# Reading the strip of relative biases into SBUF from its stored line, in place of a copy in HBM

## The chip, the cores and the metric

The kernel runs on one Trainium2 chip, as one program on 8 cores. No core waits for another: each computes the parts that all tokens share for itself and the parts of its own 64 tokens alone. The metric is the device time in microseconds of the slowest core. The profile is of one execution; times without a core are those of core 3, the slowest in it.

## The reference, cut to what matters

A hybrid decoder block: a half-step SwiGLU FFN, a mixer of two branches (a gated linear attention and a sparse attention with an indexer), a second FFN, and a final norm. The change concerns the bias that the sparse attention adds to its logits. It depends only on the distance between query and key and on the head:

```
h = h + 0.5 * swiglu(rmsnorm(h, norm_ffn1), ffn1_w_gate, ffn1_w_up, ffn1_w_down)
...
dist = qpos[None, :, None] - idx
bias = rel_bias[rel_bucket(dist)].astype(jnp.float32)
logits = logits + jnp.transpose(bias, (0, 3, 1, 2))
logits = jnp.where(valid[:, None], logits, -jnp.inf)
p = jax.nn.softmax(logits, axis=-1).astype(v.dtype)
```

There are 8 heads (AH), 528 positions (NT) and 64 own queries per core (OWN). For one head the bias of all pairs of query and key is one line of 64 + 528 = 592 numbers, of which each query takes a stretch of 528, shifted by one from that of its neighbour.

## The kernel before

**FFN1.** Every core computes it for all 528 positions. Its weights come as a stream of chunks (the list STREAM): "gate" and "up" chunks of 128x1024 numbers (512 KB), and "down" chunks of 128x384 or 128x512. The list goes in six parts: for the first two, six gate and up chunks and then eight down chunks of 192 KB. SyncE loads each chunk into one of three buffers "raw" (line 365), ScalarE rounds it to "wh" (the helper hi, line 471), GpSimd computes the rest "wl" (the helper lo, line 413), and TensorE multiplies with both (line 741). SyncE waits for wl of the chunk three earlier before it loads the next. So a late load holds up ScalarE, then GpSimd, then TensorE.

**Ring.** Between the chunks SyncE loads the first five weights of the later stages in quarters of 512 KB, one after every second chunk, into the five slots of "ring" (line 375). After FFN1 the same line loads whole weights of 2 MB, each as soon as a slot is free.

**Bias.** TensorE computes the line for 8 heads (lines 801, 802) after chunk 5, ScalarE copies it to SBUF and stores it in HBM as bias_line, 8 x 592 numbers (line 513). At chunk 9, in the first run of down chunks, ScalarE issues the copy in HBM from bias_line to bias_strip, 512 rows (head, query) of 528 numbers (line 516). The source steps by 592 from head to head, by -1 from query to query and by 1 along a row. At the end of FFN1 ScalarE issues the load of bias_strip into "strip" in SBUF, 128 partitions with four rows of 528 numbers each (line 536); two heads fill the 128 partitions. Behind it on ScalarE come a load of the function table and the square root of the second norm (lines 537 and 484). VectorE adds strip to the logits tile by tile (line 1358), after it has waited for the semaphore strip_in.

**Queues.** DMAs are issued on two queues: SyncE's, q1 in the profile, has all weights, and ScalarE's, q10, has all transfers of the bias. An engine carries out its instructions in the order in which they stand in the code; there is no scheduler.

Of the kernel before, what the change touches and what calls it, by code (L numbers as in the profile page):

```python
# [22 lines left out]
F32 = mybir.dt.float32  # L23
# [6 lines left out]
P = 128  # L30
# [3 lines left out]
NT = SEQ + META  # L34
HALF = NT // 2
OWN = SEQ // CORES
# [8 lines left out]
AH, DH = 8, 128  # L45
# [12 lines left out]
LINE = 592  # L58
# [9 lines left out]
TILES = AH * OWN // P  # L68
# [65 lines left out]
def build(nc, io):  # L134
    ctx = ExitStack()
    with ctx:
        def sem(name):
            return ctx.enter_context(nc.semaphore(name))
# [122 lines left out]
        strip = put("strip", [P, TILES, NT])  # L261
# [20 lines left out]

        pb = ctx.enter_context(nc.psum_tensor("pb", [P, 8, BANK], F32))
        bias_line = nc.dram_tensor("bias_line", (AH, LINE), F32)
        bias_strip = nc.dram_tensor("bias_strip", (AH * OWN, NT), F32)

        def wide(b):

# [39 lines left out]
        s = {n: sem(n) for n in names}  # L328
# [24 lines left out]
        def _(sp):  # L353
            def stream(g):
                kind = STREAM[g]
                if kind[0] == "down":
                    _, m, k0, n = kind
                    src, cols = io["w_down1"][m][:, k0 * P:(k0 + n) * P], n * P
                elif kind[0] in ("gate", "up"):
                    src, cols = io["w_up1"][2 * kind[1] + (kind[0] == "up")], KT * P  # L360
                else:
                    src, cols = io["w_all"][0 if kind[0] == "misc" else 1 + kind[1]], KT * P
                if g >= RAW:
                    sp.wait_ge(s["w_lo"], g - RAW + 1)
                sp.dma_start(raw[:, g % RAW, 0:cols], src).then_inc(raw_in[g % RAW], 16)
# [96 lines left out]
        def _(act):  # L462
# [3 lines left out]
            def hi(g):  # L466
                cols = STREAM[g][3] * P if STREAM[g][0] == "down" else KT * P
                act.wait_ge(raw_in[g % RAW], 16 * (g // RAW + 1))
                if g >= SPLIT:
                    act.wait_ge(s["w_used"], g - SPLIT + 1)  # L470
                act.activation(wh[:, g % SPLIT, 0:cols], raw[:, g % RAW, 0:cols], ACT.Copy).then_inc(s["w_hi"], 1)  # L471

            def gained(m, gain):
                act.activation(xh[:, m, :], hT[:, m, :], ACT.Copy, scale=vecs[:, gain + m:gain + m + 1])\
                   .then_inc(s["x_hi"], 1)

            def square(n, m):
                if n or m >= 6:
                    act.wait_ge(s["ss_acc"], n * KT + m - 1 if n else m - 5)
                act.activation(sq_of(n, m)[:, :], hT[:, m, :], ACT.Square).then_inc(s["squared"], 1)  # L480
# [22 lines left out]
            for g in range(G_MISC):  # L503
                kind = STREAM[g]
                if g:
                    hi(g + SPLIT)
                if g == 5:

                    act.wait_ge(s["line_mm"], 1)
                    act.activation(line[:, 0:BANK], pb[0:AH, 4, :], ACT.Copy).then_inc(s["line_ok"], 1)  # L510
                    act.activation(line[:, BANK:LINE], pb[0:AH, 5, 0:LINE - BANK], ACT.Copy).then_inc(s["line_ok"], 1)
                    act.wait_ge(s["line_ok"], 2)
                    act.dma_start(bias_line.ap(), line[:, :]).then_inc(s["line_st"], 16)
                if g == 9:
                    act.wait_ge(s["line_st"], 16)
                    act.dma_start(bias_strip.ap().rearrange("(h q) n -> h q n", q=OWN),
                                  bass.AP(bias_line, OWN - 1, [[LINE, AH], [-1, OWN], [1, NT]])).then_inc(s["line_st"], 16)
                if g == 12:
                    act.wait_ge(s["consts2"], 16 * CONSTS)
                    act.activation(zh[GLR, 0:GH * DK], wlr[GLR, :], ACT.Copy).then_inc(s["zh_ok"], 1)  # L520
                if kind[0] == "gate":
                    act.wait_ge(s["evac"], g + 1)
                    act.activation(sg[:, :], zg[:, :], ACT.Sigmoid).then_inc(s["sig"], 1)  # L523
                elif kind[0] == "up":
                    k = K_OF[kind[1]]
                    act.wait_ge(s["evac"], g + 1)
                    act.activation(ah[:, k, :], actf[:, :], ACT.Copy).then_inc(s["act_hi"], 1)  # L527
                elif kind[2] + kind[3] == FT:
                    m = kind[1]
                    act.wait_ge(s["evac"], g + 1)  # L530
                    gained(m, V_MIX)
                    square(1, m)

            act.wait_ge(s["act_lo"], FT)
            act.wait_ge(s["line_st"], 32)
            act.dma_start(strip[:, :, :], bias_strip.ap().rearrange("(t p) n -> p t n", p=P)).then_inc(s["strip_in"], 16)
            act.activation(rms2[:, :], eps[:, :], ACT.Sqrt)
            act.wait_ge(s["ss_sum"], 2)
            root(two(sq[0][:, :]), wide(4), s["rms_ok"])
# [59 lines left out]
            for i, (c, j) in enumerate((c, j) for c in UTOK_ORDER for j in range(2)):  # L599
                n = CHUNKS[c][1]  # L600
# [124 lines left out]
        def _(pe):  # L725
# [54 lines left out]
            for g in range(G_MISC):  # L780
                kind = STREAM[g]
                if kind[0] == "down":
                    _, m, first, n = kind
                    if m == 0:
                        come = (s["act_lo"], first)
                        chunk_mm(g, n, ah, al, come, range(n - 1))
                        chunk_mm(g + 1, n, ah, al, None, range(n - 1))
                        chunk_mm(g, n, ah, al, come, range(n - 1, n))
                        chunk_mm(g + 1, n, ah, al, None, range(n - 1, n))
                    elif m > 1:  # L790
                        chunk_mm(g, n, ah, al)
                elif g == 0:
                    for ks in (range(0, 4), range(4, 8)):
                        chunk_mm(0, KT, xh, xl, (s["x_lo"], 0), ks)
                        chunk_mm(1, KT, xh, xl, None, ks)
                    norm_sum(0)
                elif g > 1:
                    chunk_mm(g, KT, xh, xl)
                if g == 5:
                    pe.wait_ge(s["biases"], 32)  # L800
                    pe.matmul(pb[0:AH, 4, :], relb[:, :], oneh[:, 0:BANK], start=True, stop=True)
                    pe.matmul(pb[0:AH, 5, 0:LINE - BANK], relb[:, :], oneh[:, BANK:LINE], start=True, stop=True)\
                      .then_inc(s["line_mm"], 1)
# [380 lines left out]
        def _(dve):  # L1184
# [153 lines left out]
            dve.tensor_tensor(gr[:, :].rearrange("p (j v) -> p j v", j=2), gr[:, :].rearrange("p (j v) -> p j v", j=2),  # L1338
                              gnorm[:, :].unsqueeze(1).to_broadcast([P, 2, DV]), ALU.mult).then_inc(s["gate_ok"], 1)
            dve.wait_ge(s["mask_ok"], 1)  # L1340
            dve.wait_ge(s["strip_in"], 16)
            dve.wait_ge(s["ek_ok"], GH)

            def first_chunk(tile):
# [231 lines left out]
```

## Time and profile before

| what | us |
|---|---|
| median of 3 runs (lowest, highest) | 724.49 (720.91, 747.34) |
| span of the profiled execution, slowest core | 717.4 |
| spans of the eight cores | 705.8 to 717.4 |
| TensorE busy on the slowest core | 680.6 (95%) |
| VectorE, ScalarE, GpSimd busy | 282.5, 206.8, 200.9 |

The span goes from the first to the last instruction of a core. No device time was recorded for the profiled execution itself; the median stands 7.1 us above its span, which holds what lies around the instructions and what differs from run to run. A share of busy time is an average over stages: TensorE is busy throughout the middle of the program and waits in a few places only, and those are where time can come from.

### The profile page before, as it was taken

The numbers are of one execution on the slowest core, as the hardware profiler recorded it, in microseconds if no ns is written. First come the engines' busy times: TensorE is split into PE (matmuls) and PEld (weight loads), VectorE is DVE, ScalarE is ACT, GpSimd is POOL, SyncE is SP. The second block draws the span as 40 slices with busy tenths as digits, with TensorE's granted clock in tenths as the row PEclk, the third lists the DMA queues.
The fourth block names the chain that finished last, engine by engine and source line by source line (L and its number), as shares of the span: only waits on it lengthen the run. The fifth ranks groups of instructions, "written<-read, shape, count | busy, mean of one in ns | idle before, by whom it ended". The sixth has DMA issues, their size and how long they took to land.

```text
span 717.4 us, 11229 instructions; the slowest of 8 cores (705.8 to 717.4 us)
## 1 busy us (share of the span) xinstructions
PE 680.6 (95%) x4955; PEld 571.4 (80%) x4955; DVE 282.5 (39%) x345; ACT 206.8 (29%) x314; POOL 200.9 (28%) x140
## 2 busy tenths in 40 slices
PE   6799699999999999999999989999999999999975
PEld 5799699999999999999999988753676854663343
DVE  3873144355316432653165696186343100020101
ACT  5332131322222222222222451305842430111110
POOL 3433252553354335433543451110080000000000
PEclk7899989999999999999999999999999999999999
DMA  8134843753372125212521250636990979599993
GB/s 244 65 108 115 215 152 94 236 177 115 73 257 90 56 59 165 87 45 70 167 74 46 73 189 6 235 121 230 333 375 5 351 259 344 181 341 337 343 351 160
DMA packets 25031, 124.50 MB, mean 174 GB/s; under 512 B 2880, under 2 KB 5696, under 8 KB 20504
## 3 DMA queue, kind: packets, MB, share of 16 engines
q1 hardware_dynamic: 23344, 121.14, 50.9%
q10 hardware_dynamic: 1640, 2.66, 1.3%
q8 instruction: 39, 0.64, 0.4%
q14 instruction: 8, 0.07, 0.0%
HBM read 123.50 MB, written 1.36 MB: 174 GB/s over the span
## 4 chain that ended last, share of the span: by engine, by line
PE 81%; DMA 10%; DVE 5%; ACT 2%; issue 1%; POOL 0%; SPq 0%; DVEq 0%; ACTq 0%
PE pb L741 52%; PE pb L763 7%; DMA ring<-in_w_own 6%; PE pb L1000 5%; PE pb L980 4%; DVE xl L1190 3%; DMA raw<-in_w_up 2%; DVE ssum L1202 2%; PE pb L1085 2%; DMA hT<-in_xT 1%; PE pb L901 1%; PE pb L1020 1%; PE pb L1062 1%; PE pb L1127 1%; PE pb L1170 1%; PE pb L755 1%
## 5 line engine op out<-in xcount | busy, mean ns | idle before, releaser
L413 POOL TENSOR_TENSOR wl<-raw,wh 128x1024 fp32r<-128x1024 f32 (+2 forms) x96 | 175.1, 1827 | 268.4 <-ACT wh L471 268.4
L741 PE MATMUL pb<-xh,wh 128*128 128x264 f32 x784 | 164.6, 292 | 15.7 <-DVE xl L1190 8.1
L741 PE MATMUL pb<-xl,wh 128*128 128x264 f32 x784 | 162.4, 289 | 0.0
L741 PE MATMUL pb<-xh,wl 128*128 128x264 f32 x784 | 161.8, 288 | 0.0
L471 ACT ACTIVATE wh<-raw 128x1024 fp32r<-128x1024 f32 (+2 forms) x97 | 80.6, 831 | 268.1 <-PE pb L741 239.2
L741 PEld LDWEIGHTS pb<-xh,wh 128*128 128x128 f32 x784 | 124.8, 192 | 18.8 <-issue 14.2
L741 PEld LDWEIGHTS pb<-xl,wh 128*128 128x128 f32 x784 | 124.3, 192 | 0.0
L741 PEld LDWEIGHTS pb<-xh,wl 128*128 128x128 f32 x784 | 123.8, 192 | 0.0
L741 PE MATMUL pb<-ah,wh 128*128 128x264 f32 x352 | 71.8, 285 | 0.0
L741 PE MATMUL pb<-ah,wl 128*128 128x264 f32 x352 | 71.6, 285 | 0.0
L741 PE MATMUL pb<-al,wh 128*128 128x264 f32 x352 | 71.6, 285 | 0.0
L1251 DVE SCALAR_TENSOR_TENSOR hT<-pb,hT 128x528 f32<-128x528 f32 x48 | 33.6, 706 | 71.7 <-PE pb L741 71.7
L741 PEld LDWEIGHTS pb<-ah,wh 128*128 128x128 f32 x352 | 54.8, 188 | 0.1
L741 PEld LDWEIGHTS pb<-al,wh 128*128 128x128 f32 x352 | 54.6, 188 | 0.0
L1230 DVE TENSOR_TENSOR g<-zg,sg 128x528 f32<-128x528 f32 x22 | 43.3, 1968 | 28.5 <-ACT sg L523 28.5
L741 PEld LDWEIGHTS pb<-ah,wl 128*128 128x128 f32 x352 | 54.5, 188 | 0.0
L1000 PE MATMUL pb<-pT,utok 128*128 128x256 f32 (+1 forms) x128 | 43.6, 485 | 0.0
L1239 DVE TENSOR_TENSOR al<-actf,ah 128x528 fp32r<-128x528 f32 x22 | 35.7, 1622 | 19.0 <-ACT ah L527 19.0
L1212 DVE TENSOR_TENSOR zg<-pb,rstd 128x528 f32<-128x528 f32 x22 | 15.6, 707 | 59.7 <-PE pb L741 59.7
L1000 PEld LDWEIGHTS pb<-pT,utok 128*128 128x128 f32 x128 | 23.7, 190 | 14.5 <-issue 12.7
L763 PE MATMUL pb<-ring,u 128*64 128x512 f32 (+1 forms) x176 | 32.5, 519 | 1.6 <-DMA ring<-in_w_own 1.6
L980 PE MATMUL pb<-u,qkT 128*128 128x264 f32 x128 | 29.6, 388 | 0.0
(251 smaller groups left out, 610.3 us busy)
## 6 DMA issues: line engine op xcount, KB each, us to landing
ring<-in_w_own SPq DMA_DIRECT2D x20, 2048.0 KB, 11.2
raw<-in_w_up SPq DMA_DIRECT2D x44, 512.0 KB, 3.7
ring<-in_w_own SPq DMA_DIRECT2D x20, 512.0 KB, 4.9
raw<-in_w_down SPq DMA_DIRECT2D x32, 256.0 KB, 2.8
late_gla<-in_w_own SPq DMA_DIRECT2D x3, 2048.0 KB, 15.3
late_bias<-in_w_own SPq DMA_DIRECT2D x3, 2048.0 KB, 18.7
late_rows<-in_w_own SPq DMA_DIRECT2D x3, 2048.0 KB, 18.9
ring<-in_w_own SPq DMA_DIRECT2D x3, 1536.0 KB, 22.4
```

Of the source, the lines that this page charges most:

```text
L413: pool.tensor_tensor(wl[:, g % SPLIT, 0:cols], raw[:, g % RAW, 0:cols], f(wh[:, g % SPLIT, 0:cols]), ALU.subtract).then_inc(s["w_lo"], 1)
L471: act.activation(wh[:, g % SPLIT, 0:cols], raw[:, g % RAW, 0:cols], ACT.Copy).then_inc(s["w_hi"], 1)
L741: mm = pe.matmul(pb[:, b + i, 0:HALF], w, x[:, k, i * HALF:(i + 1) * HALF], start=k == 0 and n == 0, stop=k == kts - 1 and n == 2)
L763: mm = pe.matmul(pb[g * OWN:(g + 1) * OWN, bank, 0:n], x(k0 + k), ring_at(name)[:, c:c + n], start=k0 + k == 0, stop=k0 + k == KT - 1)
L980: mm = pe.matmul(pb[:, 2 * (t % 2) + i, 0:HALF], qkT[:, k, t * P:(t + 1) * P], u[:, k, i * HALF:(i + 1) * HALF], start=k == 0, stop=k == K ...
L1000: mm = pe.matmul(pb[:, bank, 0:n_out], utok[0:n, c - 1, m * P:(m + 1) * P], pT[0:n, c - 1, cols], start=False, stop=c == len(CHUNKS) - 1)
L1085: mm = pe.matmul(pb[g * OWN:(g + 1) * OWN, bank, 0:PART], x[:, k * OWN:(k + 1) * OWN], ring_at(pair[k // 4])[:, o:o + PART], start=i == 0, ...
L1190: dve.scalar_tensor_tensor(out=xl[:, m, :], in0=hT[:, m, :], scalar=col(gain, m), in1=f(xh[:, m, :]), op0=ALU.mult, op1=ALU.subtract).then ...
L1212: dve.tensor_tensor(two(dst), wide(PAIR[g]), two(rstd[:, :]), ALU.mult).then_inc(s["evac"], 1)
L1230: dve.tensor_tensor(g2[:, :], zg[:, :], sg[:, :], ALU.mult).then_inc(s["gated"], 1)
L1239: dve.tensor_tensor(al[:, k, :], actf[:, :], f(ah[:, k, :]), ALU.subtract).then_inc(s["act_lo"], 1)
L1251: dve.scalar_tensor_tensor(out=two(hT[:, m, :]), in0=wide(PAIR[g]), scalar=0.5, in1=two(hT[:, m, :]), op0=ALU.mult, op1=ALU.add).then_inc( ...
```

## The change

The copy in HBM and its tensor bias_strip are removed. The load of the strip at the end of FFN1 becomes four loads, one for each row of 528 numbers that a partition holds, each straight from bias_line with the stepping source that the copy had, for two heads instead of eight. The wait for the stored line stays at chunk 9 and before the loads; VectorE waits for four landings instead of one.

```diff
-        bias_strip = nc.dram_tensor("bias_strip", (AH * OWN, NT), F32)
...
                 if g == 9:
                     act.wait_ge(s["line_st"], 16)
-                    act.dma_start(bias_strip.ap().rearrange("(h q) n -> h q n", q=OWN),
-                                  bass.AP(bias_line, OWN - 1, [[LINE, AH], [-1, OWN], [1, NT]])).then_inc(s["line_st"], 16)
...
             act.wait_ge(s["act_lo"], FT)
-            act.wait_ge(s["line_st"], 32)
-            act.dma_start(strip[:, :, :], bias_strip.ap().rearrange("(t p) n -> p t n", p=P)).then_inc(s["strip_in"], 16)
+            act.wait_ge(s["line_st"], 16)
+            for t in range(TILES):
+                act.dma_start(strip[:, t, :], bass.AP(bias_line, t * (AH // TILES) * LINE + OWN - 1,
+                                                      [[LINE, AH // TILES], [-1, OWN], [1, NT]])).then_inc(s["strip_in"], 16)
             act.activation(rms2[:, :], eps[:, :], ACT.Sqrt)
...
-            dve.wait_ge(s["strip_in"], 16)
+            dve.wait_ge(s["strip_in"], 16 * TILES)
```

On ScalarE, in the first run of down chunks, these instructions stand in a row before (wh and raw are the chunk's buffers):

```order
L471 ACTIVATE wh<-raw 128x384 [waits w_used,raw_in2]
L471 ACTIVATE wh<-raw 128x384 [waits w_used,raw_in0]
L516 DMA bias_strip<-bias_line 512x1x528 [waits line_st]
L471 ACTIVATE wh<-raw 128x384 [waits w_used,raw_in1]
L471 ACTIVATE wh<-raw 128x1024 [waits w_used,raw_in2]
```

And the same place in the changed kernel:

```order
L470 ACTIVATE wh<-raw 128x384 [waits w_used,raw_in2]
L470 ACTIVATE wh<-raw 128x384 [waits w_used,raw_in0]
L470 ACTIVATE wh<-raw 128x384 [waits w_used,raw_in1,line_st]
L470 ACTIVATE wh<-raw 128x1024 [waits w_used,raw_in2]
```

The copy is gone, and its wait for line_st is now on the chunk's instruction behind it. On ScalarE at the end of FFN1, before (xh and sq belong to the last column of the second norm's input):

```order
L474 ACTIVATE xh<-hT,vecs 128x528 [waits evac]
L480 ACTIVATE sq_89<-hT 128x528 [waits ss_acc]
L536 DMA strip<-bias_strip 128x4x528 [waits line_st,act_lo]
L537 ACT_TABLE_LOAD
L537 ACTIVATE rms_70<-eps 128x1
L484 ACTIVATE sq_88<-pb,eps 128x528 [waits ss_sum]
```

And in the changed kernel:

```order
L473 ACTIVATE xh<-hT,vecs 128x528 [waits evac]
L479 ACTIVATE sq_89<-hT 128x528 [waits ss_acc]
L534 DMA strip<-bias_line 128x1x528 [waits line_st,act_lo]
L534 DMA strip<-bias_line 128x1x528 x3
L536 ACT_TABLE_LOAD
L536 ACTIVATE rms_70<-eps 128x1
L483 ACTIVATE sq_88<-pb,eps 128x528 [waits ss_sum]
```

Four DMAs stand where one stood, ahead of the table load and the root; nothing else has moved.

## Rows read from the trace of the kernel before

**Rows 1.** Spans and mean granted TensorE clock, the four latest cores.

```profile
core 1: 716.7 us, clock 0.981
...
core 3: 717.4 us, clock 0.982
...
core 5: 714.0 us, clock 0.982
...
core 7: 717.1 us, clock 0.978
```

**Rows 2.** The chain that ended last, in order of time: start, us, what.

```profile
70.82 16.95 DMA raw<-in_w_up
...
476.00 9.46 DMA ring<-in_w_own
...
672.48 34.27 DMA ring<-in_w_own
```

**Rows 3.** The page, DMA issues: count, KB each, median us to landing.

```profile
raw<-in_w_up SPq DMA_DIRECT2D x44, 512.0 KB, 3.7
```

**Rows 4.** Timeline of TensorE after its pause: start, us, what, idle before.

```profile
91.42 0.78 PE L741 MATMUL pb<-xh,wh 128*128 128x264 f32 x2 [7.43 <-POOL wl L413]
92.00 0.64 PE L741 MATMUL pb<-xl,wh 128*128 128x264 f32 x2
```

**Rows 5.** Windows of 1 us: PE, PEld, DVE, ACT, POOL busy, PEclk, DMA share, GB/s.

```profile
86.00:87.00 1.00, 0.00 (x0) 0.00 (x0) 0.00 (x0) 0.00 (x0) 0.00 (x0) 1.00 0.50 198
...
88.00:89.00 1.00, 0.00 (x0) 0.00 (x0) 0.00 (x0) 0.97 (x2) 0.07 (x1) 0.50 0.31 121
...
90.00:91.00 1.00, 0.00 (x0) 0.00 (x0) 0.00 (x0) 0.84 (x1) 1.00 (x1) 0.50 0.13 52
```

**Rows 6.** Timeline, issues of DMAs on ScalarE's and SyncE's queue.

```profile
69.20 0.75 ACTq L516 DMA_DIRECT2D bias_strip<-bias_line  x1
...
73.38 2.70 SPq L375 DMA_DIRECT2D ring<-in_w_own  x1
```

**Rows 7.** DMA queues from 80 to 88 us: packets, MB, share of sixteen engines.

```profile
q10 hardware_dynamic: 270, 0.57, 24.7%
```

**Rows 8.** Timeline of ScalarE in the second passage.

```profile
139.68 1.06 ACT L471 ACTIVATE wh<-raw 128x1024 fp32r<-128x1024 f32 x1 [2.72 <-DMA raw<-in_w_up]
```

**Rows 9.** Windows, the rest of FFN1.

```profile
105.00:400.00 295.00, 295.00 (x2415) 295.00 (x2414) 127.42 (x122) 77.24 (x104) 121.45 (x68) 1.00 0.36 111
```

**Rows 10.** Windows from 66 to 105 of cores 1, 3, 5, 7, in this order.

```profile
66.00:105.00 39.00, 31.97 (x245) 31.67 (x244) 12.06 (x12) 8.56 (x11) 15.68 (x9) 0.91 0.68 197
...
66.00:105.00 39.00, 31.55 (x245) 31.18 (x244) 12.15 (x13) 8.58 (x12) 15.54 (x9) 0.91 0.68 197
...
66.00:105.00 39.00, 38.16 (x311) 37.78 (x310) 14.45 (x15) 11.29 (x16) 19.32 (x11) 1.00 0.66 197
...
66.00:105.00 39.00, 33.12 (x254) 32.94 (x254) 12.80 (x14) 9.13 (x12) 16.23 (x10) 0.91 0.68 197
```

**Rows 11.** The chain of core 5, its last load.

```profile
667.30 36.08 DMA ring<-in_w_own
```

**Rows 12.** Timeline of ScalarE at the end of FFN1.

```profile
424.62 0.40 ACTq L536 DMA_DIRECT2D strip<-bias_strip  x1
...
425.85 1.28 ACT L537 ACT_TABLE_LOAD   x1
...
432.44 0.70 ACT L484 ACTIVATE sq<-pb,eps 128x528 f32<-128x528 f32 x1 [5.09 <-PE pb L749]
```

**Rows 13.** The tile strip: ns min/median/max, first and last start; landing.

```profile
L1358 DVE TENSOR_TENSOR pr<-pb,strip x4: 697/707/708, 527.4 to 551.7; 128x528 f32<-128x528 f32 x4
...
DMA to landing us min/median/max: 8.0/8.0/8.0
```

**Rows 14.** DMA queues from 426 to 433 us.

```profile
q10 hardware_dynamic: 528, 1.08, 44.7%
q1 hardware_dynamic: 34, 0.11, 3.8%
```

## The prediction

> **What bounds the kernel now.** I began with the page and the list of cores. The slowest of eight cores spans 717.4 us, and the cores do not exchange data, so the time is that of whichever core is last. Four are late, at 717.4, 717.1, 716.7 and 714.0 us [rows 1]. The measured median, 724.49 us, lies 7.1 us above the profiled span; I carry this as a constant, since the change touches neither the start nor the end.
>
> Next I read the chain of waits of core 3, looking for links that are a transfer. There are three that matter [rows 2]: the load of a FFN1 weight chunk issued at 70.82 us takes 16.95 us, a projection weight issued at 476.00 takes 9.46, and the last weight load takes 34.27. The first stands out. The median load of that kind and size takes 3.7 us [rows 3]. On TensorE it shows as 7.43 us of idle before 91.42, after which a pair of matmuls takes 0.64 us [rows 4]; the granted clock is 0.50 in the windows just before [rows 5], the 1.2 GHz level, and TensorE had done nothing from 84 on.
>
> What happens at 70 us? ScalarE's queue issues the 1 MB copy in HBM at 69.20, and SyncE's issue of a ring piece at 73.38 takes 2.70 us beside it [rows 6]. From 80 to 88 the copy's queue still moves 270 packets and fills 24.7% of the sixteen engines [rows 7]. At 86 the DMA share is only 0.50 though TensorE is waiting for data, and at 90 it is 0.13 [rows 5]: the copy, and the loads that share engines with it, drag on a part of the engines while the others are done.
>
> Is the copy to blame, or would the weights alone stall there? The same program step comes again some 62 us later: eight short down chunks, then the 512 KB chunks, with ring pieces in between, and no copy. There, on core 3, ScalarE waits 2.72 us at most for a chunk, and TensorE is busy for all 295 us from 105 to 400 [rows 8, 9]. That is the best evidence in the trace, and I take the stall as the copy's.
>
> **The change part by part.**
>
> *The copy goes.* On core 3, TensorE is busy 31.55 us of the 39 from 66 to 105, so 7.45 are idle; the mean clock of 0.91 says that 39 x 0.09 = 3.5 us are lost to the lower level, of which 3.4 us x 0.5 = 1.7 lie in the idle time from 88 to 91.4, leaving 1.8. Sum: 9.2 us. The same sum gives core 1 7.03 + 1.8 = 8.8 and core 7 5.88 + 1.8 = 7.7. Core 5 has 38.16 busy at a clock of 1.00, so it gains 0.84 at most [rows 10]. New spans, if nothing later is limited otherwise: core 1 707.9, core 3 708.2, core 7 709.4, core 5 713.2. The slowest core is then core 5 and the span falls by 717.4 - 713.2 = 4.2 us, not 9.2. Core 5 was not much delayed by the copy in this execution; its lateness has other sources.
>
> *Its issue.* The 0.75 us on ScalarE at 69.20 [rows 6] lie in idle time; worth nothing. The wait for the stored line stays where it was and is long met.
>
> *Where does the stall go?* Everything behind it on a core is released by TensorE, so it shifts as a block, up to the last weight load: 34.27 us on core 3 and 36.08 on core 5 [rows 2, 11]. When the cores come closer together in time, their final loads overlap more. I put 0 to 36.08 - 34.27 = 1.8 us on cores 1, 3 and 7 for this; with 1.8 they end at 709.7 to 711.2, still before core 5.
>
> *The four loads.* One load of 1056 KB, issued in 0.40 us [rows 12] and landing 8.0 us later, becomes four. VectorE first reads the strip at 527.4 [rows 13], 102.8 us after the issue. The price of a row: 44.7% x 7 us x 16 engines / 528 packets = 0.095 us from the contiguous strip [rows 14], and 24.7% x 8 x 16 / 270 = 0.117 us for the copy, which reads the same overlapping, backward-stepping lines that the new loads read [rows 7]. Over sixteen engines 512 rows are 3.0 to 3.7 us of work. But the copy looked as if it held half of the engines, and the outermost count of its source was 8; the new sources have 2. If the engines follow that count, all four loads sit on two of them: 256 rows each, 24.3 to 30.0 us, the last landing near 450 to 455. That is 72 us or more before the strip is read, so the cover holds and the cost is nothing either way. I lean to two engines, and the sum does not depend on it.
>
> The Trainium skill, "DMA: Bandwidth & Descriptors", section "Why a DMA increments its semaphore by 16 and not by 1", has such a rule: a transfer runs on the largest number of engines up to sixteen that divides the outermost count of both sides, on the lowest-numbered ones. By it the copy has 8 engines, which the share of 0.50 agrees with, and each new load has 2, the same 2 for all four; it speaks against this form of the load, but for the sum it would only move the landing within the cover.
>
> *Four issues on ScalarE.* Nearest rows are the old load's 0.40 us, the copy's 0.75, which has the same kind of source, and the 2.70 us of the slowed issue: 1.6 us, 3.0 us or 10.8 us in all. I take 3.0. Behind them on ScalarE stand the table load at 425.85 (1.28 us) and the root of the second norm at 432.44, which comes after 5.09 us of idle, released by TensorE [rows 12]. With 3.0 the issues end at 427.6 and the table load at 428.9, 3.5 us ahead of the root: nothing. With 10.8 they end at 435.4, and the root, the reciprocal and all who wait for them are up to 4.5 us late. I keep 0 and 4.5. There is no gain to be had here, because the root waits for TensorE already. VectorE's wait for 64 instead of 16 has nothing queued that was not already behind it.
>
> *Sum.* This execution alone: -4.2 us. But which core is delayed by the copy, and by how much, differs (0.8 to 9.2 us on the four above), and three of the four latest owe their place to it. Where no core is late for another reason the gain is the whole 9.2. Between 4.2 and 9.2 I take 6.0, nearer to the profiled case: 724.5 - 6.0 = 718.5 us.
>
> **The rivals.**
>
> 1. *The whole stall is gained.* For it: cores 1, 3 and 7 all show it, within 0.7 us of one another in span; core 5's lateness may be a matter of that execution. Against: core 5 at 713.2 has nothing to gain. Time: 724.5 - 9.2 = 715.3 us.
>
> 2. *The weights stall anyway.* The ring pieces and the first 512 KB chunks meet at 70 us with or without the copy, and cores 1, 3, 5 and 7 would wait for them. For it: ScalarE does wait 2.72 us in the second passage. Against: TensorE on core 3 idles for none of it there. Time: 724.5 us, as before.
>
> 3. *The loads crawl and meet the weights: slower.* The mechanism is that of the copy, moved to 424.6 us: rows on few engines, interleaved with weight loads on these. In the copy 64 rows per engine, at eight engines, took from 69.2 to past 90, some 22 us; four such blocks one after another on two engines would take 88 us, to 512. Then the weight issued at 476.00, for which TensorE already waits with no slack [rows 2], is stretched as the chunk beside the copy was, by 16.95 - 3.7 = 13.2 us, with 1.8 for the clock: 15.0 lost against 6.0 gained, 724.5 + 9.0 = 733.5 us. It decides from a strip that takes more than 476.0 - 424.6 = 51.4 us. Against: those 22 us were spent beside weight transfers that filled the engines by themselves, and between 426 and 433 the weights' queue moves next to nothing, so that the strip's queue alone makes up the 44.7% there [rows 14], so 24 to 30 us is nearer. By the rule of the Trainium skill above, that page allows this rival, since it puts the four loads on two engines.
>
> 4. *ScalarE is held by its own issues*, 4.5 us against the 6.0 gained: 723.0 us.
>
> That the change doesn't do what it says would show as copy packets after 69 us; the changed program has none to send.
>
> **How the numbers follow.** Forecast (gain 4 to 8 us) 0.60; the whole stall or a little more 0.16; the weights stall anyway 0.10; held issues 0.07; crawling loads 0.04; anything beyond, either side, 0.03. About 2%, 14.5 us, is what a measurement of this kernel can tell from no change: below 710.0 counts as faster, above 739.0 as slower. No worked case reaches 710; that needs a stall on the slowest core larger than any here, and I give it 0.05 out of rival 1 and the rest. Beyond 739.0, out of rival 3 and the rest: 0.02. The remaining 0.93 is within 2%. The range runs from the lowest time before less the whole stall, 720.9 - 9.2 = 711.7, to the forecast's constant plus the dearer issues, 724.5 + 4.5 = 729.0, trimmed to 728 since a gain of nothing with the full 4.5 is two cases at once.
>
> **What would show it.** The copy and its packets are gone after 69 us, the chunk's load issued near 70.8 lands within 6 us, and TensorE is busy without a break from 66 to 105 at a clock of 1.00 on cores 1, 3 and 7. The slowest core then owes its place to the start, to the wait near 476 or to the last load. The four issues take about 0.75 us each; the strip's queue is active at a DMA share of 0.12 for some 25 us if two engines carry it, near 1 for 4 us if sixteen do; the root at 432 has not moved relative to TensorE. I am wrong if TensorE still idles near 84 us (the copy was innocent), if it idles more near 485 than before (rival 3), or if the later stages grow by what the early one gave back.

## The result and the profile after

The changed kernel takes 719.74 us, the median of 12 runs (718.96 to 722.52). The kernel before took 723.4 us beside it (nine runs). The ratio is 0.9951, 95% interval 0.9935 to 0.9967: half a per cent faster, 3.5 us, below the 2% that would count as faster. I had forecast 718.5 us, a gain of 6.0. Executions and cores that ran disturbed, at a lower granted clock on part of the chip, are left out of the medians, comparisons and means here (with its three such runs the kernel before has a median of 724.1).

The slowest core is now core 4, with the span of the old profile to 0.3 us. Spans and clocks of the cores that answer to [rows 1], and core 4:

```profile
core 1: 716.0 us, clock 0.983
...
core 3: 715.7 us, clock 0.980
core 4: 717.1 us, clock 0.982
core 5: 710.5 us, clock 0.985
...
core 7: 716.2 us, clock 0.980
```

Taken alone, these two lists would say that nothing was gained. A single profile isn't the place to read half a per cent: the profile before was of a short execution. Over the executions that have each core's span on record, the slowest core takes 719.4 and 720.6 us before (medians of 21 and 17) and 717.8 in the changed kernel (median of 12).

**The stall has gone.** This is the line of the page on ScalarE's queue (packets, MB, share); before it was 1640 packets of 2.66 MB:

```profile
q10 hardware_dynamic: 1112, 1.57, 0.7%
```

Of the 528 packets that are missing the copy had 520: its 512 rows and a closing packet for each of eight engines. The other eight are closing packets of the strip, whose one load on sixteen engines has become four on two. The windows from 66 to 105 us, for cores 1, 3, 5, 7 and then 4, answer to [rows 10]. The first number behind the width is the time in which TensorE is busy:

```profile
66.00:105.00 39.00, 38.60 (x316) 38.33 (x314) 17.80 (x18) 11.71 (x16) 19.38 (x11) 1.00 0.66 177
...
66.00:105.00 39.00, 38.80 (x318) 38.62 (x317) 16.76 (x17) 10.84 (x14) 18.42 (x10) 1.00 0.60 188
...
66.00:105.00 39.00, 39.00 (x321) 39.00 (x321) 17.42 (x17) 11.35 (x15) 18.47 (x10) 1.00 0.64 192
...
66.00:105.00 39.00, 38.76 (x317) 38.58 (x317) 18.03 (x18) 11.89 (x17) 19.68 (x12) 1.00 0.63 186
...
66.00:105.00 39.00, 38.71 (x317) 38.53 (x317) 18.01 (x18) 12.05 (x17) 19.85 (x12) 1.00 0.62 185
```

Where cores 1, 3 and 7 stood still for 5.9 to 7.5 us, none now misses more than 0.4, and the clock is 1.00 throughout. Three links of core 3's chain (start, us, what) answer to [rows 2]:

```profile
67.05 5.76 DMA raw<-in_w_up
...
467.43 8.78 DMA ring<-in_w_own
...
663.24 38.91 DMA ring<-in_w_own
```

The 16.95 us load is one of 5.76. The last load, 34.27 us before, takes 38.91: some of what was won early is given back here.

**A second place where time is given back** is ScalarE at the end of FFN1. Its timeline on core 3 answers to [rows 12] (ACTq rows are issues, the number in brackets is idle time of the engine):

```profile
414.11 0.61 ACTq L534 DMA_DIRECT2D strip<-bias_line  x1
...
414.75 10.57 ACTq L534 DMA_DIRECT2D strip<-bias_line  x3
425.35 1.28 ACT L536 ACT_TABLE_LOAD   x1 [10.03 <-issue]
426.65 0.20 ACT L536 ACTIVATE rms<-eps 128x1 f32<-128x1 f32 x1
426.76 0.69 ACT L483 ACTIVATE sq<-pb,eps 128x528 f32<-128x528 f32 x1
```

Before, the root started 7.8 us behind the issue, because it waited for TensorE. Now it starts 12.65 us behind it and has no idle time of its own in front: ScalarE was held by the issues for 11.2 us. The chain of core 3 shows which of them:

```profile
414.11 0.61 ACTq L534
...
415.51 4.33 ACTq L534
...
419.87 5.45 ACTq L534
```

The first two issues take some 0.6 us each. The third takes 3.3 to 4.3 and the fourth 5.1 to 5.8 on the eight cores. What a late root does is seen on TensorE. First core 3, root 12.65 us behind the first issue (transposes of misc, first gate matmul, product with the ring):

```profile
432.33 0.44 PE L828 MATMUL pb<-ident,misc 128*64 128x128 f32 x4
434.40 0.48 PE L817 MATMUL pb<-mz,wz 48*128 48x264 f32 x2 [1.63 <-issue]
434.81 5.36 PE L762 MATMUL pb<-ring,u 128*64 128x256 f32 x32
```

Then core 4, where the root came after 12.20:

```profile
439.11 0.44 PE L828 MATMUL pb<-ident,misc 128*64 128x128 f32 x4
439.48 0.51 PE L817 MATMUL pb<-mz,wz 48*128 48x264 f32 x2
439.92 3.67 PE L762 MATMUL pb<-ring,u 128*64 128x256 f32 x32
```

There is no pause on core 4; why is taken up under `copy_and_four`. On core 3 the pause is only 1.63 us, but behind it the same 32 matmuls take 5.36 us instead of 3.67. The windows of core 3 say why; the number behind POOL's is the granted clock, and it falls to its 1.2 GHz level right after the pause:

```profile
434.00:435.00 1.00, 0.60 (x4) 0.49 (x6) 0.97 (x3) 0.00 (x0) 0.00 (x0) 0.99 0.13 49
435.00:436.00 1.00, 1.00 (x7) 0.49 (x6) 1.00 (x3) 0.00 (x0) 0.00 (x0) 0.50 0.20 67
436.00:437.00 1.00, 1.00 (x8) 0.64 (x6) 1.00 (x3) 0.00 (x0) 0.00 (x0) 0.50 0.13 49
```

The loads themselves sit on two engines, as I had leaned to. The queue in the window from 416 to 440 us of core 3 (answers to [rows 14]):

```profile
DMA  2001111111111111111111111111111121111100
...
q10 hardware_dynamic: 520, 1.08, 12.3%
```

The share stands at a tenth or so, two of sixteen engines, from 416.2 to 439.1. VectorE reads the strip first at 518.1, so 79 us of cover are left.

**Stages.** To see where the time lies on all cores I cut each core's span at four instructions: the first matmul of the bias line; the first transpose of misc behind FFN1 (line 828 or 829); the sum of the indexer's scores; and the first matmul on the squares for the norm ahead of the second FFN (line 1151, 1150 in the changed kernel). What lies behind the fourth cut, the second FFN and the final norm, is called the last stage here; the expectations below speak of the last norm, but mean this cut. Means in us over the cores of each profile:

| profile | FFN1 behind the bias line | to the indexer's sum | last stage | slowest core |
|---|---|---|---|---|
| before | 380.3 | 23.4 | 68.6 | 717.4 |
| changed | 375.5 | 25.1 | 71.6 | 717.1 |

Between the third cut and the fourth every core of every kernel takes about 181 to 187 us, of which the last 161.0 never vary by more than 0.1. So FFN1 wins 4.8 us on the mean core, the issues give back 1.7, and the last stage 3.0: on the mean core of these two profiles nothing is left. What the time gained is the slowest core's, as `changed_again` shows over more executions.

### The profile page after: what moved, and what is told of

Read it like the earlier page. It is cut to its first block and busy times, and to the rows that moved or that the text cites. A ratio compares the mean times of both kernels' runs of the same rounds, so it can differ in the third digit from the quotient of the medians.

```text
span 717.1 us, 11231 instructions; the slowest of 8 cores (707.6 to 717.1 us)
## 1 busy us (share of the span) xinstructions
PE 681.2 (95%) x4955; PEld 570.3 (80%) x4955; DVE 281.4 (39%) x345; ACT 206.6 (29%) x314; POOL 201.1 (28%) x140
## 3 DMA queue, kind: packets, MB, share of 16 engines
q1 hardware_dynamic: 23344, 121.14, 51.4%
## 5 line engine op out<-in xcount | busy, mean ns | idle before, releaser
L740 PE MATMUL pb<-xh,wh 128*128 128x264 f32 x784 | 163.3, 290 | 12.7 <-DVE xl L1189 10.9
L740 PE MATMUL pb<-ah,wl 128*128 128x264 f32 x352 | 71.6, 285 | 0.0
L740 PE MATMUL pb<-al,wh 128*128 128x264 f32 x352 | 71.6, 285 | 0.0
```

The costliest lines, as they stand in the source:

```text
L740: mm = pe.matmul(pb[:, b + i, 0:HALF], w, x[:, k, i * HALF:(i + 1) * HALF], start=k == 0 and n == 0, stop=k == kts - 1 and n == 2)
```

## The experiments

I had two open questions: whether the copy costs by its lopsided spread over engines or by its bytes, and where the gain went. Four kernels ran beside 21 runs of the kernel before (median 721.39), four more beside 17 (722.61), and three at last for their traces. The diffs are cut to what is changed.

### four_on_sixteen: the four loads spread over all engines

Against the changed kernel. The line is stored as 64 overlapping rows (8 heads x 8 groups of queries), so that the source's outermost count is 16:

```diff
-        bias_line = nc.dram_tensor("bias_line", (AH, LINE), F32)
+        bias_line = nc.dram_tensor("bias_line", (AH * GROUPS, GLINE), F32)   # 8, 8, 536
...
-                act.dma_start(strip[:, t, :], bass.AP(bias_line, t * (AH // TILES) * LINE + OWN - 1,
-                                                      [[LINE, AH // TILES], [-1, OWN], [1, NT]])).then_inc(s["strip_in"], 16)
+                act.dma_start(strip[:, t, :], bass.AP(bias_line, t * (P // GQ) * GLINE + GQ - 1,
+                                                      [[GLINE, P // GQ], [-1, GQ], [1, NT]])).then_inc(s["strip_in"], 16)
```

> The changed kernel with the line stored as 64 overlapping rows (one per head and group of eight queries, 137 KB), so that the outermost count of each of the four loads is 16 and not 2. Theory 1 (the loads sat on two engines, and ScalarE's third and fourth issue waited for these two): four issues of about 0.6 us, 2.5 us in all instead of 10.6, strip packets over in 6 us instead of 23, the root of the second norm right after its sum, the stretch from the first transpose after FFN1 to the indexer's sum back at 23.3 us on every core instead of 23.3 to 26.7; time 2 to 3 us below the changed kernel, ratio to before near 0.991. Rival (the overlapping, backward source is slow whatever the engines): the issues and the 23 us stay, ratio 0.995 as the changed kernel.

Measured: 718.50 us (8 runs), ratio 0.9949 [0.993, 0.9969]; 0.991 was expected. The issues shrink and the root waits for TensorE again (ScalarE, core 3):

```profile
417.18 0.60 ACTq L536 DMA_DIRECT2D strip<-bias_line  x1
...
417.81 2.50 ACTq L536 DMA_DIRECT2D strip<-bias_line  x3
420.34 1.28 ACT L538 ACT_TABLE_LOAD   x1 [1.95 <-issue]
421.63 0.20 ACT L538 ACTIVATE rms<-eps 128x1 f32<-128x1 f32 x1
424.23 0.70 ACT L484 ACTIVATE sq<-pb,eps 128x528 f32<-128x528 f32 x1 [2.39 <-PE pb L750]
```

The stretch to the indexer's sum is back at 23.4 us on all eight cores. So the long issues are a matter of two engines. They are not all at 0.6 us: the third takes 1.0 to 1.9 us on seven of the eight cores, and all four together 2.9 to 3.9. The time itself can't be told from the changed kernel's, and the last stage, 71.5 us, is as long as there.

### copy_sixteen: the copy kept, on all engines

Against the kernel before, with the line stored in the same 64 rows:

```diff
-                    act.dma_start(bias_strip.ap().rearrange("(h q) n -> h q n", q=OWN),
-                                  bass.AP(bias_line, OWN - 1, [[LINE, AH], [-1, OWN], [1, NT]])).then_inc(s["line_st"], 16)
+                    act.dma_start(bias_strip.ap().rearrange("(h q) n -> h q n", q=GQ),
+                                  bass.AP(bias_line, GQ - 1, [[GLINE, AH * GROUPS], [-1, GQ], [1, NT]])).then_inc(s["line_st"], 16)
```

> The kernel before, with its copy in HBM and its single strip load kept, but the line stored as 64 overlapping rows, so that the copy's outermost count is 64 and not 8. Theory 1 (the copy hurt because it was lopsided, on eight engines, and the chunks' loads wait for their slowest engine): the stall near 84 us shrinks from 7.4 to under 2 us, ratio near 0.994. Rival (its bytes and row accesses hurt, read and write of 1 MB while weights are due): the same bytes on sixteen engines still delay the 512 KB chunk by 5 us or more and TensorE idles 3 us or more, ratio near 1.00.

Measured: 723.35 us (11 runs), ratio 1.0015 [0.9998, 1.0032]. The stall stays. Core 3, the window of the stall and a link of its chain:

```profile
66.00:105.00 39.00, 34.48 (x259) 34.11 (x258) 13.18 (x14) 10.16 (x13) 16.22 (x10) 0.91 0.77 197
```

```profile
70.64 13.95 DMA raw<-in_w_up
```

The copy's packets are 528 there against 520 before: 512 rows and one closing packet for each of 16 engines, or 8. TensorE misses 1.5 to 4.5 us on every core, now core 5 among them. So my picture of a copy that drags on one half of the engines was right about the halves and wrong about the cause: evenly spread, the copy costs the same. Beside the chunks of weights, its bytes and rows are what delays them.

### copy_and_four: the copy kept, and the four loads beside it

Against the kernel before. The copy still runs, but nobody reads it:

```diff
-            act.dma_start(strip[:, :, :], bias_strip.ap().rearrange("(t p) n -> p t n", p=P)).then_inc(s["strip_in"], 16)
+            for t in range(TILES):
+                act.dma_start(strip[:, t, :], bass.AP(bias_line, t * (AH // TILES) * LINE + OWN - 1,
+                                                      [[LINE, AH // TILES], [-1, OWN], [1, NT]])).then_inc(s["strip_in"], 16)
...
-            dve.wait_ge(s["strip_in"], 16)
+            dve.wait_ge(s["strip_in"], 16 * TILES)
```

> One half of the change: the copy stays in the program (nobody reads it), the strip comes by the four loads from the line. If the two halves are independent, the copy's stall near 84 us is there as before (7 us on the late cores), and ScalarE's issues hold the root by 6 us as in the changed kernel, so the time is 1 to 3 us above before, ratio 1.001 to 1.004. If the issues only hurt when the cores are in phase, it is as before, 1.000.

Measured: 722.67 us (10 runs), ratio 1.0008 [0.9987, 1.0029], an interval that holds both expected cases. All of the gain hangs on the copy. Core 0, the latest here, stalls as core 3 did before:

```profile
66.00:105.00 39.00, 33.09 (x252) 32.82 (x251) 12.44 (x14) 8.77 (x13) 16.42 (x10) 0.91 0.68 197
```

But the loads cost nothing here, and that is instructive (ScalarE, core 3):

```profile
417.12 0.56 ACTq L537 DMA_DIRECT2D strip<-bias_line  x1
...
417.71 8.66 ACTq L537 DMA_DIRECT2D strip<-bias_line  x3
426.40 1.28 ACT L539 ACT_TABLE_LOAD   x1 [8.07 <-issue]
427.69 0.20 ACT L539 ACTIVATE rms<-eps 128x1 f32<-128x1 f32 x1
427.80 0.69 ACT L484 ACTIVATE sq<-pb,eps 128x528 f32<-128x528 f32 x1
```

The root comes 9.5 to 10.9 us behind the first issue, 2.1 to 4.1 us after TensorE has its sum ready, and the stretch to the indexer's sum is still 23.4 to 23.5 us on all cores. In the changed kernel's three profiles the root comes 11.5 to 12.8 us behind the first issue, 4.1 to 6.4 after the sum, and the stretch takes 23.4 to 26.8. The same traces show where the edge lies. The first gate matmul (line 817 in the changed kernel) never starts less than 7.64 us behind the root. TensorE is at the transposes ahead of it 18.0 to 18.3 us behind the first issue on some cores and 19.6 on others. I estimate from this that a root up to some 10.7 us behind the issue costs no pause on the former, and up to some 12.3 on the latter, of which core 4 above, with its root at 12.20, is one. Counted from the sum, the stretch follows the lateness: 23.4 to 24.2 us up to 5.0 us late, 24.8 to 25.2 from 5.3 to 5.7, and 26.6 to 26.8 from 5.9. Why the same issues took 8.1 to 9.5 us here and 10.1 to 11.3 there is open.

### four_behind_root: the issues moved behind the root

Against the changed kernel, still on two engines:

```diff
-            for t in range(TILES):
-                act.dma_start(strip[:, t, :], bass.AP(bias_line, t * (AH // TILES) * LINE + OWN - 1,
-                                                      [[LINE, AH // TILES], [-1, OWN], [1, NT]])).then_inc(s["strip_in"], 16)
             act.activation(rms2[:, :], eps[:, :], ACT.Sqrt)
             act.wait_ge(s["ss_sum"], 2)
             root(two(sq[0][:, :]), wide(4), s["rms_ok"])
...
             hi(G_MISC + 3)
+            for t in range(TILES):
+                act.dma_start(strip[:, t, :], bass.AP(bias_line, t * (AH // TILES) * LINE + OWN - 1,
+                                                      [[LINE, AH // TILES], [-1, OWN], [1, NT]])).then_inc(s["strip_in"], 16)
```

> The changed kernel with its four loads issued on ScalarE behind the root of the second norm and the chunk behind it, instead of ahead of the table load; still on two engines. Theory 1 (only the issues ahead of the root cost time): the root is at its old place, the stretch behind FFN1 is 23.3 us again unless the zh copy waits (ScalarE has 3.9 us idle there, the issues need 10.6, so up to 6 us may come back in the copy of misc): time between the changed kernel and 2 us above it, ratio 0.995 to 0.998. Rival (the two engines' traffic, not the issues, delays the weights behind it): the ring's loads land as late as in the changed kernel wherever the issues stand, and the stretch at 465 to 490 is unchanged.

Measured: 716.85 us (5 runs), ratio 0.9939 [0.9916, 0.9961]. The root waits for TensorE, and the 10 us of issues hold another, less urgent instruction (core 3):

```profile
424.75 0.70 ACT L483 ACTIVATE sq<-pb,eps 128x528 f32<-128x528 f32 x1 [4.25 <-PE pb L748]
...
425.47 10.37 ACTq L544 DMA_DIRECT2D strip<-bias_line  x3
435.89 0.64 ACT L547 ACTIVATE zh<-misc 48x528 fp32r<-48x528 f32 x1 [9.49 <-issue]
```

The stretch takes 23.5 to 24.6 us, mean 24.0 against 25.1, so the long issues cost mainly what they hold up. The ratio is a little below the 0.995 to 0.998 expected, but its interval overlaps the changed kernel's, 0.9935 to 0.9967.

### changed_again: the changed kernel beside the second group

> The changed kernel itself, on the same chip as the three below, since differences of 0.2% between calls say nothing. Expected ratio to before 0.995 (0.993 to 0.997); median of the latest core 2 us above the next kernel's if ScalarE's issues cost time, equal to it if they do not.

Measured: 718.82 us (8 runs), ratio 0.9952 [0.9932, 0.9972], the first result once more. Beside the kernel before, the slowest core's span falls from 720.6 to 716.9 us (medians) and the mean core's from 713.1 to 711.8. The gain is mostly that of the slowest core.

### sixteen_behind_root: both repairs

The diffs of `four_on_sixteen` and `four_behind_root` together.

> Both repairs together: the line stored as 64 overlapping rows, so that each of the four loads has an outermost count of 16, and the loads issued behind the root and one chunk. Theory 1 (issues ahead of the root cost 0 to 3.4 us per core): about 2 us faster than the changed kernel, ratio 0.992. Rival (what is left is set by the late weights, which take longer when the two cores of a pair come there together): no faster than the changed kernel within 0.2%, although the stretch behind FFN1 is 23.4 us on all cores.

Measured: 717.12 us (5 runs), ratio 0.9927 [0.9897, 0.9956], 1.7 us below the changed kernel beside it, near the 2 us of Theory 1, though the intervals of the two ratios overlap. ScalarE on core 3:

```profile
422.21 0.70 ACT L484 ACTIVATE sq<-pb,eps 128x528 f32<-128x528 f32 x1 [3.66 <-PE pb L750]
422.30 0.60 ACTq L546 DMA_DIRECT2D strip<-bias_line  x1
422.93 1.87 ACTq L546 DMA_DIRECT2D strip<-bias_line  x3
427.77 0.64 ACT L549 ACTIVATE zh<-misc 48x528 fp32r<-48x528 f32 x1 [3.92 <-DVE misc L1213]
```

Neither the root nor zh waits for an issue. The four issues take 2.5 us instead of 11.

### copy_at_23: the copy in the second run of down chunks

Against the kernel before, the copy issued at chunk 23 instead of 9:

```diff
-                if g == 9:
+                if g == 23:
```

> The kernel before with its copy issued at chunk 23 instead of 9, in the second run of short down chunks, at the same distance to the 512 KB chunks; the line is stored as before. If the copy makes the stall, TensorE is busy from 66 to 105 us (over 38.5 of 39 on all cores) and idles 2 to 7 us between 125 and 165 on the late cores, with the time as before, ratio 0.998 to 1.002. Rival (a stall near 84 us comes from the start, from the first ring pieces meeting the chunks, whatever the copy does): it stays near 84 us.

Measured: 717.36 us (7 runs), ratio 0.9942 [0.9906, 0.9978]; 0.998 to 1.002 was expected, and missed. Moving the copy by 14 chunks gains as much as removing it, as far as the intervals tell. The stall moves along, but is smaller. Core 6, the worst, around the old place and the new one:

```profile
66.00:105.00 39.00, 37.85 (x310) 37.67 (x309) 17.23 (x17) 11.41 (x16) 19.56 (x12) 1.00 0.65 186
120.00:165.00 45.00, 41.30 (x324) 40.93 (x323) 17.60 (x18) 11.65 (x15) 20.70 (x12) 0.96 0.70 203
```

Core 6 misses 3.7 us of 45, core 3 none; in the changed kernel, without any copy, a core misses 1.9 there at most, in three profiles. The mean core's FFN1 takes 377.2 us, 3.1 less than before and 1.7 more than in the changed kernel. Behind it this kernel gives less back: it keeps the single load, and its stretch to the indexer's sum is 23.4 us. The passages look alike in the program; in what they differ for the copy isn't settled.

### four_on_four: four engines

The line stored as 16 rows of 560 (GROUPS, GQ, GLINE = 2, 32, 560), issues where the change has them; the source's outermost count is 4.

> The changed kernel with the line stored as 16 rows, so that each of the four loads has an outermost count of 4: half as many rows per engine as in the changed kernel. If an engine's queue takes some 128 rows of these loads and the next issue waits for room (the changed kernel's first two issues took 0.6 us, the third and fourth 4.3 and 5.5), the four issues take about 0.6 us each, 128 rows in all per engine, and the strip is in after 12 us. If the wait comes with the third issue whatever the rows, two issues are still long.

Measured: 716.95 us (4 runs), ratio 0.9927 [0.9899, 0.9955], the same as with both repairs. ScalarE on core 3:

```profile
417.40 0.58 ACTq L536 DMA_DIRECT2D strip<-bias_line  x1
...
418.00 2.74 ACTq L536 DMA_DIRECT2D strip<-bias_line  x3
```

Over two engines the four loads put 256 rows on each, over four 128, over sixteen 32. Issues of 2.7 us and more come only with 256, and there only from the third load on, when 128 rows for each engine have been handed over. That agrees with a queue that takes some 128 rows of each engine, after which the issue waits for room; I saw these three points and none between. Shorter delays come without that: the fourth issue takes 0.6 to 1.5 us here, and the third up to 1.9 in `four_on_sixteen`, which the count of rows doesn't explain.

### before_again, before_third, changed_third: is the last stage really longer?

The kernels unchanged, for their traces alone.

> The kernel before, once more, for its trace alone. The question is whether the last stage, from the first matmul on the last norm's output to the end, is really shorter in the kernel before. In its first profile it took 67.0 to 70.0 us on the eight cores, mean 68.6, against 71.6 and 70.6 in two profiles of the changed kernel. If the change lengthens it: mean 67.5 to 69.5 here. If the first profile was a lucky one: 70 to 71.5, with the slowest core's span at 719.5 to 721 instead of 717.4.

> The same kernel and question. If the change lengthens the last stage: mean 67.5 to 69.5 us. If the first profile was a chance: 70 to 71.5. In both, the stretch from the bias line to the first transpose behind FFN1 should again be 380 us on the mean and 384 or more on one core of most pairs.

> The changed kernel, a third profile. If the change lengthens the last stage: mean 70.5 to 71.6 us. If not: anywhere from 68.6 up, overlapping the kernel before. The four issues should again put the table load 10 to 11.4 us behind the first issue, and the stretch behind FFN1 should take 23.4 us on cores where the root comes less than 12 us behind the first issue and up to 26.8 where it comes later.

Stages of all profiles, means over the cores in us:

| profile | FFN1 behind the bias line | to the indexer's sum | last stage |
|---|---|---|---|
| before, before_again, before_third | 380.3, 381.1, 381.0 | 23.4 in all | 68.6, 69.4, 68.1 |
| changed, changed_again, changed_third | 375.5, 376.2, 376.4 | 25.1, 25.1, 24.3 | 71.6, 70.6, 70.8 |
| copy_sixteen, copy_and_four | 381.3, 380.5 | 23.4, 23.4 | 70.4, 69.7 |
| copy_at_23 | 377.2 | 23.4 | 69.2 |
| four_on_sixteen, four_on_four | 376.5, 376.4 | 23.4, 23.4 | 71.5, 70.3 |
| four_behind_root, sixteen_behind_root | 375.9, 376.3 | 24.0, 23.4 | 69.3, 69.5 |

In these profiles it is longer, as the first case of each expectation had it: none of the changed kernel comes below 70.6 and none of before above 69.4; the means are 71.0 and 68.7. But the table does not tie this to the stall. With the issues behind the root FFN1 is as short, and the last stage takes 69.3 and 69.5 us; with the copy and its stall kept it takes 70.4 and 69.7. These are single profiles. What lengthens the stage stays open.

The stage waits for the last weight load of 2 MB, while the DMA engines are full. Cores next to each other (0 and 1, 2 and 3, and so on) reach it at different times, and the closer together, the longer it takes both: over 50 pairs of all profiles, 70.9 us where they are under 5 us apart (12 pairs), 69.9 from 5 to 7.5 (26), and 69.1 above (12); the correlation is -0.57, the slope -0.33 us for each us. Inside single profiles the slope is half of that. Before, pairs are 7.4 us apart on the mean of three profiles, in the changed kernel 5.4; by the slopes these 2.0 us make 0.3 to 0.7 of the 2.3. Even this may be chance of the profiles: over the executions on record a pair's spans differ by 7.3 us before (38 executions) and by 6.9 in the changed kernel (20). The distance of two cores wasn't set by hand in any run. For the other 1.6 us or more I have no cause.

`changed_third` also missed my rule that a root more than 12 us behind the issue lengthens the stretch up to 26.8: its core 3, at 12.70 us, took 24.2, where core 3 of `changed_again`, at 12.68, took 26.7. It reached the transposes 19.6 us behind the issue and not 18.3, so that only 0.3 us of pause was left.

## Why the prediction was right, and where a step was off

**The copy is the cause of the stall: right.** Without it TensorE is busy from 66 to 105 us but for 0.5 us at most in the first profile and 1.4 in all of them; `copy_and_four`, which keeps it, gains nothing, and in `copy_at_23` the stall moves with it. Rival 2 has fallen, but for pauses of this size, which the weights make by themselves.

**Its size, 6.0 us: too high for what arrives at the end.** In FFN1 it was well sized: 4.8 us on the mean core, and up to some 10 on the late ones (385.3 to 375.0 on core 3). The measured 3.5 lies just below the gain of 4 to 8 that the prediction named; the 6.0 was a choice between 4.2 and 9.2 and not worked out. The sum behind it mis-sized the two terms that follow.

**"With 3.0 the issues end at 427.6 ... nothing": the step that failed most plainly.** The issues took 11.2 us in all. I had the price, 10.8, as the upper bound from SyncE's slowed issue, and took 3.0, from the copy's row. That 10.8 came so near was luck: it is four times 2.70, and the issues took 0.6, 0.7, 4.3 and 5.5. The copy's row was of one issue with nothing queued ahead of it; the third and the fourth issue have 128 rows for each engine ahead of them. The root was then 4.1 to 6.3 us late, against 4.5 worked out, but the first 4 to 5 us of lateness cost nothing or little, and what lies behind costs up to 3.4 us by way of a pause and TensorE's lower clock, 0.9 to 1.7 us on the mean core. I had found the two engines in this very argument and used them for the landing alone, where they cost nothing. That was the miss: a transfer on few engines shows first in its issue.

**"I put 0 to 1.8 us for this": too small.** The last stage grew by 2.3 us on the mean core over three profiles each; core 3's last load by 38.91 - 34.27 = 4.6. The reason given (cores closer in time) explains a third of it at most, and the rest is open.

**"... or if the later stages grow by what the early one gave back": this sign of being wrong came in large part.** Over three profiles each, FFN1 falls by 4.8 us on the mean core, and the stages behind it grow by 4.3: 1.4 in the stretch to the indexer's sum, 0.6 in the stage behind that, 2.3 in the last. The shift as a block did not hold on the mean core. The time gained because the slowest core had lost more to the stall than the mean core: 385.3 us of FFN1 against 380.3 in `before`.

**A constant of 7.1 us between span and median: wrong.** Where a run's device time and its spans are both recorded, they differ by 1.8 to 2.1 us. The rest was that the profile showed a short execution: its slowest core was at 717.4, where 719.4 and 720.6 are the medians. It didn't hurt because I only took differences, but it made "core 5 is last anyway" weigh too much: `before_again` has core 3 at 722.7 and core 5 at 707.2. Which core is slowest changes from run to run, but in all five profiles with the copy at chunk 9 it is one that the stall had caught (FFN1 of 385.3, 385.8, 385.4, 382.3 and 388.1 us in `before`, `before_again`, `before_third`, `copy_sixteen` and `copy_and_four`), so its gain counts.

**Two engines, 24.3 to 30 us, free by cover: right.** The strip's 512 rows took 22.9 us on core 3, 0.090 us for each of the 256 rows of an engine, and landed at 439, earlier than the 450 named, since all of it came earlier. The Trainium skill, "DMA: Bandwidth & Descriptors", section "Why a DMA increments its semaphore by 16 and not by 1", ties the engines to the outermost count; packets of 520 for four loads (2 closing ones each) and of 528 for the copy's 64 rows agree with it. Rival 3, which needed a strip of 51.4 us, has fallen.

**The drag of one half of the engines: wrong as a reason,** by `copy_sixteen`. It carried no number of the sum.

The result, 719.74, is thus the forecast's mechanism, the stall gone, with rival 4 on top of it at a smaller price and a longer last stage whose cause is open.

## What to carry to other kernels

Before spending DMA issues on an engine that others wait for, count the rows that each DMA engine gets from them: up to 128 rows for each engine, no issue here took more than 1.9 us; beyond that one took up to 6.7. A store laid out for the wider spread (more, overlapping rows) cost nothing that these runs show. Put such issues behind the urgent instruction, not ahead of it. And follow a gain to the end on all cores: here the mean core gave back most of what it had won, and only the slowest core's gain reached the time.

## What the runs showed of the hardware

- Of four issues that differ in nothing but the address, 128 rows each over two DMA engines, the first two took 0.5 to 0.8 us and the last two 2.7 to 6.7 in all profiles. The same rows over four or sixteen engines took at most 1.9 us for an issue.
- A copy of 1 MB within HBM beside a stream of 512 KB loads stretched one of these from 3.7 us to 13.95 even when spread over sixteen engines, though it adds 11.6% to the engines' busy share in its window from 66 to 105; 14 chunks later it cost less than half as much.
- A pause of 1.6 us on TensorE brought the granted clock from 1.00 to 0.50, so that 32 matmuls took 5.36 us for 3.67. On core 6 a pause of 1.41 us did the same.
- Two neighbouring cores that came to the memory-bound stage 0.9 us apart took 73.4 us for it, where pairs more than 7.5 us apart took 69.1; another pair, 0.6 us apart, took 71.6. Why pairs differ so wasn't tested.
